# Where the short group stands: feed-forward groups of 4, 4 and 3 pairs of blocks in place of 3, 4 and 4

## The edit

The number of groups stays three; the first now has four pairs of blocks and the last three. In all, 11 pairs and 24 down units remain in each feed-forward layer. The widths of the down weights that are loaded and split follow the groups (768 columns for three pairs, 1024 for four), and so do two points at which GpSimd copies the attention bias (`skews`, now after blocks 9 and 17 in place of 7 and 15).

```diff
-GROUPS = [(0, 3), (3, 7), (7, 11)]
+GROUPS = [(0, 4), (4, 8), (8, 11)]
```

## The program it belongs to

```python
for l in range(DEPTH):                      # DEPTH = 2
    h = h + 0.5 * swiglu(rmsnorm(h, norm_ffn1[l]), wg1[l], wu1[l], wd1[l])
    h = h + mixer(rmsnorm(h, norm_mix[l]))  # GLA heads and chunk-band attention, one projection in, one out
    h = h + 0.5 * swiglu(rmsnorm(h, norm_ffn2[l]), wg2[l], wu2[l], wd2[l])
y = rmsnorm(h, final_norm)

def swiglu(h, wg, wu, wd):
    return (silu(h @ wg) * (h @ wu)) @ wd
```

## Where the time went without the edit

| what | value |
|---|---|
| time, median of 3 runs | 2072.74 us (2071.79 to 2075.56) |
| the profiled execution's own time | 2075.14 us |
| its span | 2073.4 us |
| PE busy | 2044.0 us (99%) |
| DVE busy | 1366.6 us (66%) |
| ACT busy | 1002.5 us (48%) |
| DMA, mean over the span | 127 GB/s |
| chain that ended last | PE 94%, ACT 2%, DVE 2%, DMA 1%, issue 1% |

### One profiled run, no edit

One profiled execution on the slowest core, in us unless ns is written; L12 is line 12 of the kernel. 1 busy time (PEld: TensorE's weight loads), 2 busy tenths in 40 slices (PEclk: granted clock), 3 DMA queues, 4 the chain that ended last, 5 costly groups with the idle time before them and its releaser, 6 DMA issues.

```text
span 2073.4 us, 39109 instructions
## 1 busy us (share of the span) xinstructions
PE 2044.0 (99%) x16368; PEld 1986.5 (96%) x16368; DVE 1366.6 (66%) x2009; ACT 1002.5 (48%) x1596; POOL 133.4 (6%) x166
## 2 busy tenths in 40 slices
PE   8999999999999999999999999999999999999997
PEld 8999999999789999999999999999987899999997
DVE  6777577445557867668786775863555587685764
ACT  7545255332665635435563543542346565352553
POOL 1000000001110000000000000000020100000000
PEclk9999999999999999999999999999999999999999
DMA  6656463222214556646454653522231336464542
GB/s 184 161 141 166 137 163 103 95 73 83 98 64 133 141 168 164 169 124 158 115 151 125 168 158 112 156 91 85 82 129 61 90 117 163 133 157 128 154 112 74
DMA packets 98607, 263.58 MB, mean 127 GB/s; under 512 B 16224, under 2 KB 16304, under 8 KB 98432
## 3 DMA queue, kind: packets, MB, share of 16 engines
q1 hardware_dynamic: 74592, 200.16, 29.2%
q0 software_dynamic: 23840, 60.92, 15.2%
HBM read 253.74 MB, written 11.44 MB: 128 GB/s over the span
## 4 chain that ended last, share of the span: by engine, by line
PE 94%; ACT 2%; DVE 2%; DMA 1%; issue 1%; SPq 0%; DVEq 0%; ACTq 0%
PE pu L685 30%; PE px L807 21%; PE pu L807 21%; PE px L685 14%; PE px L951 2%; PE px L987 1%; PE px L962 1%; PE px L762 1%; PE px L714 1%; PE px L922 0%; DMA raw<-in_down 0%; PE pu L723 0%; PE px L856 0%; PE px L893 0%; PE px L932 0%
## 5 line engine op out<-in xcount | busy, mean ns | idle before, releaser
L1107 ACT ACTIVATE wh<-raw 128x1024 fp32r<-128x1024 f32 (+2 forms) x114 | 115.9, 1016 | 338.9 <-PE pu L685 222.3
L685 PE MATMUL pu<-zh,wh 128*128 128x272 f32 x1024 | 224.5, 300 | 2.5 <-DVE wl L1552 1.6
L685 PE MATMUL pu<-zl,wh 128*128 128x272 f32 x1024 | 211.5, 288 | 0.0
L685 PE MATMUL pu<-zh,wl 128*128 128x272 f32 x1024 | 211.4, 288 | 0.0
L1552 DVE TENSOR_TENSOR wl<-raw,wh 128x1024 fp32r<-128x1024 f32 (+1 forms) x138 | 160.7, 1164 | 50.1 <-ACT wh L1107 40.7
L685 PEld LDWEIGHTS pu<-zh,wh 128*128 128x128 f32 x1024 | 158.7, 188 | 23.4 <-issue 16.9
L685 PEld LDWEIGHTS pu<-zl,wh 128*128 128x128 f32 x1024 | 160.9, 188 | 0.0
L685 PEld LDWEIGHTS pu<-zh,wl 128*128 128x128 f32 x1024 | 160.2, 189 | 0.0
L594 POOL DMA_DIRECT2D raw_y<-in_gate_up x86 | 75.1, 873 | 1302.1 <-DMA raw_y<-in_gate_up 1302.1
L1582 DVE TENSOR_TENSOR wl<-raw,wh 128x1024 fp32r<-128x1024 f32 x86 | 105.2, 1223 | 59.9 <-ACT wh L1144 59.1
L1144 ACT ACTIVATE wh<-raw 128x1024 fp32r<-128x1024 f32 x86 | 91.2, 1060 | 109.6 <-PE px L807 37.9
(11 more groups left out here) (331 smaller groups left out, 6454.6 us busy)
## 6 DMA issues: line engine op xcount, KB each, us to landing
raw<-in_gate_up SPq DMA_DIRECT2D x88, 512.0 KB, 4.1
raw_y<-in_gate_up SPq DMA_DIRECT2D x88, 512.0 KB, 3.9
raw_y<-in_gate_up POOLq DMA_DIRECT2D x86, 512.0 KB, 5.6
raw<-in_down SPq DMA_DIRECT2D x64, 512.0 KB, 3.7
raw<-in_w_in SPq DMA_DIRECT2D x50, 512.0 KB, 3.5
raw_q<-in_gate_up SPq DMA_DIRECT2D x86, 256.0 KB, 4.0
raw<-in_down SPq DMA_DIRECT2D x32, 384.0 KB, 3.8
raw<-in_w_out SPq DMA_DIRECT2D x16, 512.0 KB, 3.6
```

What stands on the lines that cost most here:

```text
L685: mm = pe.matmul(out[:, a, 0:HALF], w[slot][:, k * P:(k + 1) * P], z[:, k, a * HALF:(a + 1) * HALF], start=(first and n == 0), stop=(last ...
L1107: act.activation(unit_hi[slot][0:rows, 0:columns], raw_of(("unit", U))[0:rows, 0:columns], ACT.Copy)\
```

## Timing with the edit

Change in run time: +0.39%.

The changed kernel takes 2080.46 us (median of 7 runs, 2079.54 to 2084.42) against 2072.74 us before (7 runs, 2071.56 to 2075.56). The ratio of the mean times is 1.0039, 95% interval 1.0027 to 1.0051: it is slower by about 8 us. The execution that was profiled is the slowest of the seven, 2084.42 us with a span of 2082.7 us, and the span is 9.3 us longer than that of the kernel before. Compared place by place, the two traces differ by about -0.5 us up to the end of f = 0, by +1.35 us at the entry of the first mixer, by +7.30 us at the boundary behind f = 1, and by +1.00 us in the last sum of squares.

A forecast was written before the change was run, and what follows sets the result against it. The prediction took TensorE to bound the kernel, busy for 2044.0 of 2073.4 us. It summed 2072.7 + 5.8 (last run of f = 1) + 0.3 (other last runs) - 0.6 (startup wait) = 2078.2 us, range 2074.0 to 2081.5.

The forecast's parts named there:

- no matmul goes, and only waits of TensorE can move the time: Whole kernel: no matmul is removed, so only new or vanished TensorE waits, from work beside the last down runs, count.
- VectorE becomes the bound in the last run of f = 1, 5.8 us late: Last down run of f = 1: VectorE free for unit 7 at 41.9 us, matmuls end at 36.1; +5.8 us, once.
- it is VectorE's amount of work, not a chain or a transfer: Last run of f = 1: lateness summed from VectorE's work, about 31.8 us for six units and 2.6 for unit 6.
- the last runs of f = 0 and 2 might cost 0.3 us: Last runs of f = 0 and 2: about 3.9 us of VectorE fits a 4.5 us unit; 0.3 us allowed in all.
- the 0.6 us wait for the hidden rows in the first run of f = 0 goes: First run of f = 0: 9 us of matmuls instead of 6 precede the use, so the wait should go; -0.6 us.
- the two small terms: The +0.3 us allowed for the last runs of f = 0 and 2, and the -0.6 us hidden-rows wait.
- The rival: VectorE's idle time and slack absorb nearly all lateness, startup wait goes: about 2072.3 us; within 0.2% had chance 0.27.

## Afterwards

### Why the prediction was right

The forecast was 2078.2 us, slower, in a range of 2074.0 to 2081.5; the kernel takes 2080.46 us, slower by about 8 us. **The main cause is one place: behind the last down run of the second feed-forward layer (f = 1), VectorE has more work than the short run has time for, and TensorE, which is busy for 99% of this kernel, stands still for it.** With the short last run in that one layer alone the kernel took 2079.73 us, 1.0035 times the kernel before; with it in the other three layers alone it took 2072.94 us, a ratio of 0.9996. The boundary cost used below is the time from the start of that down run to the matmuls for the next layer's sum of squares, less the run's own matmuls: it grew from 11.32 to 18.62 us, by 7.3.

Point by point:

- *That no matmul goes, and only waits of TensorE can move the time.* Right. A down run of four pairs is 48.1 us and one of three 36.1 us on either side of the change, and everything is gained or lost between such pieces.
- *That VectorE becomes the bound in the last run of f = 1, 5.8 us late.* Right in mechanism and nearly in size. The sum put VectorE at unit 7, the last of the eight results that it takes in the run, at 41.9 us from the start of the run, where the matmuls end at 36.1; the trace has it at 41.65. It was made from the old timeline, by taking out the idle time and 0.25 us for each narrower split. In the new trace VectorE idles for 0.5 us from the first result to the last. The next block started 5.75 us late, and with the clock kept up by extra matmuls in the gap the boundary cost 5.54 us more than before. One thing was named wrongly: the forecast had the block wait for its input sums, and the wait that ends last is for its first weight split, which VectorE makes ahead of unit 7's result. It is late by nearly the same amount, so the size did not suffer, which is luck in part.
- *That it is VectorE's amount of work, not a chain or a transfer.* It was assumed and holds. When the adds of the sums of squares for the next norm were nearly taken out (2 columns in place of 544), the time fell to 2076.94 us. When the low parts of the combined inputs were nearly taken out as well, it fell to 2073.21 us, a ratio of 1.0002 to the kernel before, with the short run in place. The next block's start went from 5.75 us late to 2.91 to 0.67 us.
- *What the sum left out: the clock.* A wait was priced at its own length. In the trace the granted clock fell to 0.50 (1.2 in place of 2.4 GHz) while TensorE stood for 4.2 us, about 2 us into the stop, and the first 21 matmuls of the next block took 0.23 us each instead of 0.125. With the gap filled by matmuls the clock stayed at 1.00 and the boundary cost 1.76 us less, read from one execution of each kernel; the times of all runs, a mean of 2081.1 us with and without the filling, do not show that gain. The Trainium skill's page "TensorE: Matmul & The Clock Gate", section "What's actually happening", says that an idle TensorE is put on 1.2 GHz and a busy one on 2.4 GHz; by that rule a gap costs more than itself, and this trace agrees, with 0.50 behind the gap and 1.00 some 5 us later. This is the term that was missing: by the three traces, the 7.3 us by which the boundary grew are 5.54 of VectorE and 1.76 of the clock.
- *That the last runs of f = 0 and 2 might cost 0.3 us.* They cost nothing that shows: both short runs are unbroken at 36.07 us, and the mixer's matmuls follow that of f = 0 at once.
- *That the 0.6 us wait for the hidden rows in the first run of f = 0 goes.* It is gone, but with the change in f = 1 alone, where f = 0 is as before, it was absent too. It is there in one execution of the old grouping and absent in the other, and the 0.6 us should not have been taken off.

With the two small terms at zero and the clock put in, the sum is 2072.7 + 5.5 + 1.8 = 2080.0 us, and 2080.46 was measured. The rival, that idle time and slack absorb the lateness, failed: the sum had already used up the idle time, the block's first wait is for a weight split that VectorE makes only after unit 6's result, and the slack between the last sums and their first use took up only 0.2 us (5.75 us late, 5.54 us paid).

### What to carry to other kernels

A stage bounded by TensorE hides the work of the other engines only up to its own length: before shortening one, add up the other engines' work in it from their timeline, idle time taken out, and compare it with the new length, at the boundary with the most beside it. Price a stop of TensorE at its length plus the slow matmuls that may follow it: here a stop of 4.2 us, with 5.5 us lost to VectorE in all, cost another 1.8. And take a wait of half a microsecond that is seen in one execution out of the sum until a second execution shows it.

### What the runs showed of the hardware

The granted clock also falls in places that no edit touches, in some executions and not in others. At the entry of the mixer behind f = 0, a projection waits for 0.8 us for a weight split in all seven traces. In the profiled execution of the changed kernel the clock fell there, from 1.00 in the first row to 0.60 in the second, and the work from the end of the long piece of 384 projection matmuls to the start of the next long piece took 11.01 us in place of 9.66:

```profile
444.60:447.00 2.40, 1.69 (x13) 1.47 (x12) 1.93 (x3) 1.67 (x2) 0.00 (x0) 1.00 0.00 0
447.00:450.00 3.00, 2.93 (x15) 2.93 (x16) 3.00 (x5) 1.98 (x3) 0.00 (x0) 0.60 0.52 178
```

The same stretch in the kernel before stays at full clock, and so it does in the changed kernel at the second mixer, 9.66 us again:

```profile
1470.80:1480.50 9.70, 8.86 (x71) 8.39 (x71) 6.17 (x7) 7.92 (x9) 0.00 (x0) 1.00 0.33 110
```

The kernel with 32 extra matmuls in TensorE's gap behind f = 1 (called filled here) lost time at both mixers, 1.3 us each. At the end of the changed kernel the six matmuls of line 714 took 2.66 us where they took 1.66 before. And at the start of the program the stretch up to the first down run took 109.6 us at a mean granted clock of 0.97 in the filled kernel and 106.6 us at 1.00 in the kernel with the new grouping in f = 0, 2 and 3 alone; nearly all of that lies in the first 96 matmuls (line 762), 15.10 us against 12.34. The times of one kernel go with such dips: of 21 runs of the kernel before, the fastest, 2070.98 us, had a mean granted clock of 0.998, and the slowest, 2077.31 us, one of 0.994. That is a likely reason why a gain of 1.8 us could be read from the stage and not from five times. With most of the adds of the sums of squares left out, a gap of 2.93 us was followed by a granted clock of 0.65 over the next 3 us, but the 1.3 us wait inside the down run of the changed kernel was followed by 1.00, as was the 0.7 us gap with most of the low parts left out too. The page "TensorE: Matmul & The Clock Gate" of the Trainium skill, in "What's actually happening", says that the number of matmuls that run slow at a kernel's start differs from run to run for one kernel. These traces, of kernels that are alike in that stretch, agree: the first 96 matmuls took 12.34 us in two of them, 14.76 in the trace of the kernel before, and 15.10 in the filled kernel. What decides it in one execution these runs do not show, neither there nor at the mixer's entry.
